# Four places for high weight parts, two for low ones, and a raw ring of four up items

**Trace summary.** The page is one execution under the profiler, slowest core; times in us unless marked ns, Lnnn a source line. Parts: engine busy times, 40 slices in busy tenths (PEclk is TensorE's granted clock), DMA queues, the critical chain, the costliest instruction groups (busy, mean ns, idle before and its releaser), DMA issues.

```text
span 1463.3 us, 21226 instructions
## 1 busy us (share of the span) xinstructions
PE 1406.3 (96%) x7117; PEld 1186.6 (81%) x7117; DVE 1150.3 (79%) x1190; ACT 932.9 (64%) x966; POOL 165.6 (11%) x288
## 2 busy tenths in 40 slices
PE   7998999989979999999999999999999999999995
PEld 6888999988867887888788788878878887887884
DVE  5775554456778898888989889799888989898895
ACT  5545443334547777777777677777777777776773
POOL 0201000002110110111111111111101101111110
PEclk9999999999989999999999999999999999999998
DMA  9446557523328999999899999999999999999981
GB/s 319 152 133 226 188 181 224 186 87 116 125 92 295 360 366 322 358 366 369 304 366 368 320 356 367 332 341 366 365 319 365 365 321 357 365 368 300 366 290 58
DMA packets 317573, 417.94 MB, mean 286 GB/s; under 512 B 16684, under 2 KB 272788, under 8 KB 317524
## 3 DMA queue, kind: packets, MB, share of 16 engines
q1 hardware_dynamic: 282020, 288.05, 60.9%
q0 software_dynamic: 35504, 129.25, 23.1%
HBM read 416.21 MB, written 1.05 MB: 285 GB/s over the span
## 4 chain that ended last, share of the span: by engine, by line
PE 87%; issue 5%; DVE 4%; ACT 2%; SPq 1%; DMA 1%; POOL 0%; DVEq 0%; POOLq 0%; ACTq 0%
PE pb L1490 38%; PE pb L1507 20%; PE pb L1191 20%; PE pb L1452 2%; ACT s13h L567 2%; PE pb L1497 2%; PE pb L1198 1%; DVE s2l L800 1%; PE pb L1273 1%; PE pb L1255 1%; PE pb L1466 1%; DVE s13l L795 1%; DMA w<-in_w_in 1%; DVE x_sb L1115 0%; DVE x_sb L1005 0%
## 5 line engine op out<-in xcount | busy, mean ns | idle before, releaser
L795 DVE TENSOR_TENSOR s13l<-w,s13h 128x2048 fp32r<-128x2048 f32 x270 | 618.8, 2292 | 191.9 <-ACT s13h L567 191.5
L567 ACT ACTIVATE s13h<-w 128x2048 fp32r<-128x2048 f32 x270 | 517.0, 1915 | 216.4 <-PE pb L1490 139.2
L1490 PE MATMUL pb<-s13h,hT_h 128*128 128x512 f32 x896 | 359.5, 401 | 0.0
L1490 PE MATMUL pb<-s13h,hT_l 128*128 128x512 f32 x896 | 350.3, 391 | 0.0
L1490 PE MATMUL pb<-s13l,hT_h 128*128 128x512 f32 x896 | 349.1, 390 | 0.0
L800 DVE TENSOR_TENSOR s2l<-w,s2h 128x1024 fp32r<-128x1024 f32 x246 | 291.3, 1220 | 5.9 <-ACT s2h L574 5.9
L574 ACT ACTIVATE s2h<-w 128x1024 fp32r<-128x1024 f32 x246 | 248.3, 1048 | 11.5 <-PE pb L1507 11.5
L522 POOL DMA_DIRECT2D w<-in_moe_w x224 | 118.9, 531 | 913.1 <-DVE s2l L800 905.1
L1490 PEld LDWEIGHTS pb<-s13h,hT_l 128*128 128x128 f32 x896 | 168.1, 188 | 37.1
L1490 PEld LDWEIGHTS pb<-s13l,hT_h 128*128 128x128 f32 x896 | 168.7, 188 | 32.5
L1490 PEld LDWEIGHTS pb<-s13h,hT_h 128*128 128x128 f32 x896 | 168.2, 188 | 31.9 <-DVE hT_l L1106 0.2
(11 more groups left out here) (224 smaller groups left out, 1453.6 us busy)
## 6 DMA issues: line engine op xcount, KB each, us to landing
w<-in_moe_w SPq DMA_DIRECT2D x448, 512.0 KB
w<-in_moe_w POOLq DMA_DIRECT2D x224, 512.0 KB, 6.6
w<-in_dense_w SPq DMA_DIRECT2D x40, 512.0 KB
w<-in_w_in SPq DMA_DIRECT2D x16, 1024.0 KB
w<-in_dense_w POOLq DMA_DIRECT2D x21, 512.0 KB, 4.9
w<-in_w_out SPq DMA_DIRECT2D x8, 1024.0 KB
w<-in_dense_w SPq DMA_DIRECT2D x4, 384.0 KB
x_sb<-in_x SPq DMA_DIRECT2D x1, 1024.0 KB, 5.1
```

The source lines that it names most:

```text
L567: nc.scalar.activation(s13h[:, n % 2], w13_wide[n % R13], ACT.Copy).then_inc(w13_hi, 1)
L795: V.tensor_tensor(s13l[:, n % 2], w13_wide[n % R13], s13h[:, n % 2].bitcast(fp32), ALU.subtract).then_inc(w13_lo, 1)
L1490: ins = mm(pb[:, u % 2, :], a[:, x, :], w[:, c % 2, k, :], start=x == 0 and i == 0, stop=x == KD - 1 and i == 2)
```

**Starting point.**

| what | value |
|---|---|
| median of three runs | 1466.35 us |
| time of the profiled execution | 1463.3 us (span) |
| TensorE busy | 1406.3 us, 96% |
| VectorE busy | 1150.3 us, 79% |
| ScalarE busy | 932.9 us, 64% |
| GpSimd busy | 165.6 us, 11% |
| bytes moved, mean rate | 417.94 MB, 286 GB/s |
| low parts of up items (VectorE) | 270 of 2292 ns |
| high parts of up items (ScalarE) | 270 of 1915 ns |
| expert up products, chain share | 38% |
| expert down products, chain share | 20% |

**Reference program.**

```python
def swiglu(t, w1, w3, w2):
    return (jax.nn.silu(t @ w1.astype(t.dtype)) * (t @ w3.astype(t.dtype))) @ w2.astype(t.dtype)

def moe_ffn(h, w_router, w1, w3, w2):
    ...
    for e in range(N_EXPERTS):
        out = out + combine[:, e:e + 1].astype(t.dtype) * swiglu(t, w1[e], w3[e], w2[e])
    return out.reshape(B, S, D)
```

**Change tried.** High parts get four places and low parts keep two. The places are chosen by item number modulo four and modulo two. The counters of used items start at 4, so ScalarE may make a high part while the item four before it has been used; VectorE gets a wait of its own, so that it overwrites a low part only after TensorE is through with the item two before. The raw ring of up items goes from seven slots to four.

```diff
-R13, R2 = 7, 4
+R13, R2 = 4, 4
+HI, LO = 4, 2
...
-        s13h = sb("s13h", [P, 2, KH, 2 * UF], fp32r)
-        s13l = sb("s13l", [P, 2, KH, 2 * UF], fp32r)
-        s2h = sb("s2h", [P, 2, D], fp32r)
-        s2l = sb("s2l", [P, 2, D], fp32r)
+        s13h = sb("s13h", [P, HI, KH, 2 * UF], fp32r)
+        s13l = sb("s13l", [P, LO, KH, 2 * UF], fp32r)
+        s2h = sb("s2h", [P, HI, D], fp32r)
+        s2l = sb("s2l", [P, LO, D], fp32r)
...
         def done2(m):
 
-            return m + 3
+            return m + HI + 1
 
         def done13(n):
 
-            return n + 3
+            return n + HI + 1
...
                 act.wait_ge(s13_used, j * (2 * NE) + (n + 1))
-                nc.scalar.activation(s13h[:, n % 2], w13_wide[n % R13], ACT.Copy).then_inc(w13_hi, 1)
+                nc.scalar.activation(s13h[:, n % HI], w13_wide[n % R13], ACT.Copy).then_inc(w13_hi, 1)
...
                 act.wait_ge(s2_used, j * (2 * NE) + (m + 1))
-                nc.scalar.activation(s2h[:, m % 2], w2[m % R2][:], ACT.Copy).then_inc(w2_hi, 1)
+                nc.scalar.activation(s2h[:, m % HI], w2[m % R2][:], ACT.Copy).then_inc(w2_hi, 1)
...
-                    act.wait_ge(s2_used, 2 * u + b + 1)
+                    act.wait_ge(s2_used, done2(2 * u + b - 2))
                     nc.scalar.activation(gT_h[:, b], d_g[:, b], ACT.Copy).then_inc(gh_r, 1)
...
                 dve.wait_ge(w13_hi, j * (2 * NE) + (n + 1))
-                V.tensor_tensor(s13l[:, n % 2], w13_wide[n % R13], s13h[:, n % 2].bitcast(fp32),
+                dve.wait_ge(s13_used, j * (2 * NE) + done13(n - LO))
+                V.tensor_tensor(s13l[:, n % LO], w13_wide[n % R13], s13h[:, n % HI].bitcast(fp32),
                                 ALU.subtract).then_inc(w13_lo, 1)
...
                 dve.wait_ge(w2_hi, j * (2 * NE) + (m + 1))
-                V.tensor_tensor(s2l[:, m % 2], w2[m % R2][:], s2h[:, m % 2].bitcast(fp32),
+                dve.wait_ge(s2_used, j * (2 * NE) + done2(m - LO))
+                V.tensor_tensor(s2l[:, m % LO], w2[m % R2][:], s2h[:, m % HI].bitcast(fp32),
                                 ALU.subtract).then_inc(w2_lo, 1)
...
-            pe.sem_inc(s13_used, 2)
-            pe.sem_inc(s2_used, 2)
+            pe.sem_inc(s13_used, HI)
+            pe.sem_inc(s2_used, HI)
...
-                return s13h[:, n % 2], s13l[:, n % 2]
+                return s13h[:, n % HI], s13l[:, n % LO]
```

More of the change, by code:

```diff
@@ L1394, in dense_down @@
                             ins = mm3(pb[:, 4 + 2 * half + t, :], (gT_h[0:r, b, ts], gT_l[0:r, b, ts]),
-                                      (s2h[0:r, b, c], s2l[0:r, b, c]), start=u == 0 and b == 0, stop=last)
+                                      (s2h[0:r, (2 * u + b) % HI, c], s2l[0:r, (2 * u + b) % LO, c]), start=u == 0 and b == 0, stop=last)
                             if last and not (half and t):
@@ L1488, in up @@
                         x = KH * (c % 2) + k
-                        for i, (a, w) in enumerate(((xsel_h, s13h), (xsel_h, s13l), (xsel_l, s13h))):
-                            ins = mm(pb[:, u % 2, :], a[:, x, :], w[:, c % 2, k, :],
+                        h, l = s13h[:, (W13_MOE + c) % HI], s13l[:, (W13_MOE + c) % LO]
+                        for i, (a, w) in enumerate(((xsel_h, h), (xsel_h, l), (xsel_l, h))):
+                            ins = mm(pb[:, u % 2, :], a[:, x, :], w[:, k, :],
                                      start=x == 0 and i == 0, stop=x == KD - 1 and i == 2)
@@ L1504, in down @@
                         pe.wait_ge(w2_lo, j * (2 * NE) + (W2_MOE + 2 * u + b + 1))
-                        for i, (a, w) in enumerate(((gT_h, s2h), (gT_h, s2l), (gT_l, s2h))):
+                        h, l = s2h[:, (W2_MOE + 2 * u + b) % HI], s2l[:, (W2_MOE + 2 * u + b) % LO]
+                        for i, (a, w) in enumerate(((gT_h, h), (gT_h, l), (gT_l, h))):
                             for half in range(2):
-                                ins = mm(pb[:, 4 + half, :], a[:, b, 0:PASS], w[:, b, half * 512:(half + 1) * 512],
+                                ins = mm(pb[:, 4 + half, :], a[:, b, 0:PASS], w[:, half * 512:(half + 1) * 512],
                                          start=u == 0 and b == 0 and i == 0,
```

**After the run.** The kernel needs nearly the same time, 0.23% more.

The changed kernel took 1469.68 us (median of 16 runs, 1465.76 to 1473.56) against 1466.45 us for the kernel before (16 runs); the ratio is 1.0023, with a 95% interval of 1.0012 to 1.0034. It is slower by a little over 3 us. The profiled execution of the changed kernel has a span of 1465.5 us, against 1463.3 us before.

A forecast was written before the change was run, and what follows sets the result against it. The prediction took TensorE to set the pace in the expert steps. Gains of 0.5 us from the steps and 1 us from the mixers, less 0.5 us for new waits, gave 1 us off: 1465.5 us, range 1460 to 1473.

The forecast's parts named there:

- no change as the likeliest case: Whole kernel: time within 0.2% of the kernel before, chance 0.55; faster by over 0.2% had 0.20, slower 0.25.
- TensorE sets the pace of the expert steps: Expert steps: TensorE bounds them, at 8.43 us per unit of 256 hidden columns (two up items, two down items).
- waits 12.0 us there for anything: Expert steps, 960 us: TensorE waits 7.3 us for first units' products and 4.7 us for the scattered sum, none for weight parts.
- ScalarE's idle time ahead of high parts is off the path: Expert steps, steady part: the change removes 1.36 us of ScalarE idle time per unit, which is not on the path.
- VectorE's idle time behind the high parts: Expert steps, steady part: 0.55 us of VectorE idle time is removed too, also not on the path.
- At the start of a step the high part cannot start earlier: Step start: the high part starts at 820.10, behind ScalarE's own work ending at 819.98; four places leave that unchanged.
- A ring of four is loaded in time: Up-item loads: a slot has 12.6 us, a whole unit takes 8.5 us, so loads arrive some 4 us ahead.
- The slower case that the prediction named: Late in each of eight steps: loads queue, ScalarE waits, 2 us lost per step, 1482 us; slower by over 0.2%: 0.25.
- The new waits of VectorE cost 0.5 us: Low parts: about 0.04 us per new wait, mostly in VectorE's idle time, giving 0.5 us back.
- the steps gain 0.5 us: Expert steps: counted as 0.5 us faster, with low parts at most half a microsecond earlier.
- The two mixers gain 1 us: The two mixers: counted as 1 us faster from the change.

**Why the prediction was wrong.**

The prediction was 1465.5 us, with no change as the likeliest case; measured were 1469.68 us, a ratio of 1.0023. Three comparisons of the two kernels, with 39 runs of the changed one, gave 1.0023, 1.0005 and 1.0019, on average 1.0016 or 2.3 us. The measured time lay inside the range of 1460 to 1473; the direction failed.

**The main cause** is one place in each of the two mixers. VectorE writes the variances of the heads, GpSimd makes 128x8 reciprocal roots of them, and VectorE normalises. In between VectorE makes a low part of an up item, 128x2048 from two operands in SBUF. Before, this low part had to wait for its high part, which ScalarE could make only when TensorE had freed a place, and which ended at 94.88 us; GpSimd had begun at 94.61 and took 1.64 us. With four places the high part was made 7 us earlier against the variances (it started 8.6 us ahead of them in place of 1.4 us), the low part was ready when its turn came, and GpSimd took 3.61 us: it was held until 1.49 us behind the low part's end. The normalisation started 3.90 us behind the start of the variances in place of 2.77 us, 1.1 us later, and TensorE lost as much in each mixer: from its last product ahead of the transposes of the heads to its first one behind them it took 3.93 and 3.92 us in place of 2.79 us, together 2.3 us more. (Of this 0.6 us in each mixer is a wait ahead of the first transpose; the rest is the transposes, which follow the heads one by one.) With the low part made to wait for GpSimd's start, and all else of the change kept, GpSimd took 1.64 us, this stretch fell from 3.91 to 2.66 us in both mixers, which is 2.5 us, and the kernel took 1467.64 us against 1469.32 us for the changed kernel beside it: 1.7 us less by the medians, 2.2 us by their ratios to the kernel before.

**The smaller cause** is in the expert steps. A step took 125.91 us before and 126.00 us after, which is 0.09 x 7 = 0.6 us over the seven steps behind the first. It stayed at 126.00 us when ScalarE was made to wait as before and only the four places and VectorE's new waits were left; with the short ring alone it was 125.88 to 125.95 us. Four kernels with the new waits and without the hold-up had ratios of 1.0009, 1.0008, 1.0009 and 1.0004, on average 1.0008 or 1.1 us. No single interval of them excludes 1, and only 0.6 us of that share is seen in the traces.

**Both together** the traces show 2.9 us. The times agree better once runs are compared at the same clock. A straight line of time against a run's mean granted clock, with one step between the two kernels of a comparison, puts the changed kernel 2.8 and 3.9 us above the kernel before (each to within 0.7 us) in the two comparisons that list the clock of both. The four kernels with the new waits and without the hold-up are 1.1 to 1.4 us above it (0.5 us), and the short ring alone and the zeroing put into the kernel before 0.0 and 0.2 us (0.6 us). So the smaller cause is real, though about half of it is not found in the traces. The line takes the clock as given; the changed kernel had the higher mean clock both times (0.9834 against 0.9814, 0.9822 against 0.9810), and whether the change itself brings that is open.

Point by point:

- *TensorE sets the pace of the expert steps, and waits 12.0 us there for anything.* Right: after the change the waits were 12.1 us, and none of ScalarE's freedom reached TensorE.
- *ScalarE's idle time ahead of high parts is off the path.* Right. Its waits for TensorE ahead of up items, 139.2 us in the expert layer on the page before, disappeared, and no time was gained. They moved to ScalarE's next work: its idle time ahead of the SiLU of the expert steps went from 92.3 to 250.6 us. VectorE's idle time behind the high parts, which the prediction thought removed as well, stayed (1.00 us a unit, where it had been 0.55 and 0.37 us).
- *At the start of a step the high part cannot start earlier, as ScalarE's own work ends right ahead of it.* Right: after the change it started at 822.38, right behind that work (822.27 and 0.20 us long).
- *A ring of four is loaded in time.* Right: the queues still ran empty between steps, and with the short ring alone the kernel took 1465.64 us, ratio 0.9997. The slower case that the prediction named, eight steps that lose 2 us each to late loads, did not occur.
- *The new waits of VectorE cost 0.5 us, and the steps gain 0.5 us.* The cost was about right for the steps, at 0.6 us, by luck in part: the 0.04 us for one wait was worked out from no row and no run shows it by itself. The gain was not there.
- *The two mixers gain 1 us.* This is the step that failed. It had the wrong sign: they lost 2.3 us of TensorE's time. No row stood behind the gain either: in the whole kernel before TensorE waited 0.4 us for low parts of up items (line below). The prediction looked at which engine waits for which, and did not ask what a low part that is ready earlier would meet on VectorE's side. The kernel before had kept out of the collision by 0.3 us, and only because the low part was late.

```profile
PE pb L1191 <- DVE s13l L795: 0.4, 2, 0.2
```

The mechanism agrees with the Trainium skill, page "SBUF — State Buffer", section "Who interferes with whom": a VectorE instruction with two SBUF inputs and a GpSimd instruction that reads SBUF contend for a shared read interface, what they share is an exclusive lock, and the order of issue decides who blocks. By that rule a root issued behind a low part of 2.29 us ends after it, and the traces agree (1.49 us behind its end in the changed kernel). In the other order the rule would have the low part blocked, and no trace here shows that: a low part that started 0.30 us behind the root took its usual 2.29 us.

"First" is not the start in the trace. With zeroing of 0.48 us put ahead of the low part, in the changed kernel and in the kernel before, GpSimd's record began 0.37 us before the low part's in both; GpSimd took 4.09 us where the low part had been ready for 7 us, and 1.64 us where its last wait was met 0.29 us after GpSimd's start. The Trainium skill, page "Perfetto Trace Analysis", section "Per-engine timelines", says that a VectorE instruction moves on to the engine's execution queue once its semaphores are satisfied, and that its reported start comes later. That the place in that queue decides who gets the interface is inferred from these runs, not seen.

**What to carry to other kernels.**

Giving an engine more room to run ahead pays only where its lateness ends a wait on the path; here 139 us of idle time ahead of the high parts were worth nothing. Before such a change, go through the short chains that pass VectorE, GpSimd and VectorE again, and ask which large two-operand instruction of VectorE stands behind GpSimd's input: if it is ready by then, GpSimd's few numbers wait for all of it. A cheap remedy, tried here in one place, is to let that instruction wait for something that happens just after GpSimd has begun (a one-element ScalarE copy of 0.20 us). And read what such a delay costs TensorE from product to product: the row of its wait showed 0.6 us of 1.1 us.

**What the runs showed of the hardware.**

- A reciprocal root of 128x8 on GpSimd took 1.64 us undisturbed and 3.61 us with a ready VectorE `tensor_tensor` of 128x2048 ahead of it; with 0.48 us of zeroing ahead of that, 4.09 us. It did so in both mixers of each trace, to within 0.02 us.
- The scatter of this kernel goes with TensorE's granted clock, which in its traces is full from 480 to 1440 us and lower in places before that, in the mixers and the dense layer (0.90 to 0.93 from 40 to 90 us in the traces of the kernel before and of the changed one). In one comparison 35 runs of the kernel before lay at 0.978 to 0.985 and 1468.94 to 1462.48 us, and the 39 runs of the changed kernel lay at 0.979 to 0.986 and 1473.56 to 1464.75 us. In one comparison the mean clocks of the two kernels differed by 0.002, which is 2 us: as much as the effect here.
